# One semaphore each for gate and up weights in a mixture of experts

## The edit

Gate and up weights of each buffer get a semaphore each. A product waits for its own weights just ahead of its first matmul; the wait for both at the head of `gate_up` goes. The branch for more than 128 tokens in an expert still waits for both. Order, transfers and matmuls stay.

```diff
-gu_ld0 gu_ld1 dn_ld0 dn_ld1 ...
+g_ld0 g_ld1 u_ld0 u_ld1 dn_ld0 dn_ld1 ...
...
                     sp.wait_ge(g_used[b], i + (NBODY * l + 1))
-                    sp.dma_start(wg[b], wg_d[e]).then_inc(gu_ld[b], 16)
+                    sp.dma_start(wg[b], wg_d[e]).then_inc(g_ld[b], 16)
                     sp.wait_ge(gu_used[b], i + (NBODY * l + 1))
-                    sp.dma_start(wu[b], wu_d[e]).then_inc(gu_ld[b], 16)
+                    sp.dma_start(wu[b], wu_d[e]).then_inc(u_ld[b], 16)
...
                     def gate_up(i, b, n):
                         e = i * 2 + b
-                        pe.wait_ge(gu_ld[b], i * 32 + (32 * (NBODY * l + 1)))
                         pe.wait_ge(q["st_ready"], e + 1)
                         pe.wait_ge(q["act_ready"], e + 2)
 
                         def half(r):
 
                             tok = hTg[b][:, :, CAP * r:CAP * r + CAP]
-                            for w, col in ((wg[b], 0), (wu[b], 256)):
+                            for w, ld, col in ((wg[b], g_ld[b], 0), (wu[b], u_ld[b], 256)):
+                                pe.wait_ge(ld, i * 16 + (16 * (NBODY * l + 1)))
                                 for k in range(KD):
```

More of the change, by code:

```diff
@@ L88 @@
 w_free rt_mm rt_pad rt_part rt_sig rt_gates h_rows hr_mm col_ld
-gu_ld0 gu_ld1 dn_ld0 dn_ld1 g_used0 g_used1 gu_used0 gu_used1 dn_used0 dn_used1
+g_ld0 g_ld1 u_ld0 u_ld1 dn_ld0 dn_ld1 g_used0 g_used1 gu_used0 gu_used1 dn_used0 dn_used1
 moe_x mrow_z zero_st pos_mm pos_ready
@@ L107, in build @@
         ada_ld, in_ld = (s["ada_ld0"], s["ada_ld1"], s["ada_ld2"], s["ada_ld3"]), (s["in_ld0"], s["in_ld1"])
-        gu_ld, dn_ld = (s["gu_ld0"], s["gu_ld1"]), (s["dn_ld0"], s["dn_ld1"])
+        g_ld, u_ld, dn_ld = (s["g_ld0"], s["g_ld1"]), (s["u_ld0"], s["u_ld1"]), (s["dn_ld0"], s["dn_ld1"])
         g_used = (s["g_used0"], s["g_used1"])
@@ L722, in gate_up @@
                             if c == 0:
-                                pe.wait_ge(gu_ld[b], i * 32 + (32 * (NBODY * l + 1)))
+                                pe.wait_ge(g_ld[b], i * 16 + (16 * (NBODY * l + 1)))
+                                pe.wait_ge(u_ld[b], i * 16 + (16 * (NBODY * l + 1)))
                             pe.wait_ge(q["act_ready"], base + (t + 1))
```

## The program it belongs to

```python
def moe(h, router_w, router_b, w_gate, w_up, w_down):
    ...
    _, idx = lax.top_k(jnp.where(in_group, sel, -jnp.inf), TOP_K)      # TOP_K = 2
    ...
    gates = jnp.sum(jax.nn.one_hot(idx, N_EXPERTS, dtype=jnp.float32) * w[..., None], axis=-2)
    hid = jnp.einsum('bld,edf->blef', h, w_gate)     # w_gate: 16 x 1024 x 512
    up = jnp.einsum('bld,edf->blef', h, w_up)        # w_up:   16 x 1024 x 512
    act = jax.nn.silu(hid) * up * gates[..., None].astype(h.dtype)
    return jnp.einsum('blef,efd->bld', act, w_down)  # w_down: 16 x 512 x 1024
```

## Where the time went without the edit

| what | value |
|---|---|
| median of 3 runs | 1154.86 us |
| profiled execution: its own time, its span | 1153.16 us, 1151.5 us |
| PE (matmul) busy | 992.7 us, 86% |
| expert products L775 (gate, up), busy | 152.2 + 139.7 us |
| expert products L807 (down), busy | 136.0 us |
| idle of PE ahead of L775 until up weights landed | 43.5 us, 13 times |
| each expert weight transfer | 2,048 KB, 17.0 to 18.7 us from issue to landing |
| expert weights, transfers in all | 96 |

### One profiled run, no edit

The page is one execution under the profiler, slowest core; times in us unless marked ns, Lnnn a source line. Parts: engine busy times, 40 slices in busy tenths (PEclk is TensorE's granted clock), DMA queues, the critical chain, the costliest instruction groups (busy, mean ns, idle before and its releaser), DMA issues.

```text
span 1151.5 us, 15091 instructions
## 1 busy us (share of the span) xinstructions
PE 992.7 (86%) x5288; PEld 529.8 (46%) x5289; DVE 395.0 (34%) x842; ACT 239.4 (21%) x462; POOL 118.2 (10%) x185
## 2 busy tenths in 40 slices
PE   5998999888998699997789879996968987999782
PEld 1343555435455454544344445553445544654440
DVE  4623300545746341111101564477261211101108
ACT  1320110100514301010001141892142100011102
POOL 5040600020000011000001230000000000000120
PEclk9999999998998889998999889998979989999997
DMA  9989680447664579999999672121083999999993
GB/s 328 408 249 336 209 252 2 164 148 293 223 216 161 207 268 410 410 413 414 414 414 412 251 255 77 69 74 73 1 336 111 411 412 413 412 393 406 412 410 127
DMA packets 118744, 316.48 MB, mean 275 GB/s; under 512 B 8649, under 2 KB 9834, under 8 KB 112476
## 3 DMA queue, kind: packets, MB, share of 16 engines
q1 hardware_dynamic: 105584, 286.32, 64.6%
q0 software_dynamic: 10336, 27.44, 7.4%
q10 hardware_dynamic: 2764, 1.92, 0.6%
HBM read 300.35 MB, written 15.31 MB: 274 GB/s over the span
## 4 chain that ended last, share of the span: by engine, by line
PE 62%; DMA 15%; DVE 8%; ACT 5%; SPq 4%; issue 3%; DVEq 2%; POOL 0%; ACTq 0%; POOLq 0%
PE ps L524 22%; PE ps L775 18%; DMA W<-in_moe_w_up 9%; PE ps L683 8%; PE ps L807 6%; DMA W<-in_ada_w 2%; PE ps L707 2%; SPq L333 2%; PE ps L554 2%; PE ps L541 2%; SPq L338 1%; DMA mods<-in_ada_w 1%; DMA W<-y_rows,row_i 1%; DMA y_rows<-h 1%; ACT hT L1134 1%
## 5 line engine op out<-in xcount | busy, mean ns | idle before, releaser
L524 PE MATMUL ps<-hT,W 128*128 128x384 f32 (+1 forms) x596 | 197.8, 491 | 3.0 <-ACT hT L1134 3.0
L775 PE MATMUL ps<-W,h 128*64 128x256 f32 x1280 | 152.2, 400 | 20.8 <-DMA W<-in_moe_w_up 19.7
L775 PE MATMUL ps<-W,hT 128*64 128x256 f32 x1152 | 139.7, 404 | 32.1 <-DMA W<-in_moe_w_up 23.8
L524 PEld LDWEIGHTS ps<-hT,W 128*128 128x128 f32 x596 | 112.4, 190 | 87.5 <-issue 9.6
L807 PE MATMUL ps<-W,mods 128*64 128x512 f32 x608 | 136.0, 592 | 0.0
L775 PEld LDWEIGHTS ps<-W,h 128*64 128x64 f32 x1280 | 95.5, 144 | 73.7 <-issue 33.3
L775 PEld LDWEIGHTS ps<-W,hT 128*64 128x64 f32 x1152 | 86.6, 146 | 81.5 <-issue 45.8
L1643 DVE TENSOR_TENSOR mods<-mods,ps 128x256 f32<-128x256 f32 x38 | 15.5, 420 | 270.9 <-ACT mods L1189 270.2
L683 PE MATMUL ps<-W,hT 128*128 128x512 f32 x192 | 87.4, 613 | 10.3 <-DVE hT L1883 9.2
L807 PEld LDWEIGHTS ps<-W,mods 128*64 128x64 f32 x608 | 43.4, 137 | 74.4 <-issue 70.1
L683 PEld LDWEIGHTS ps<-W,hT 128*128 128x128 f32 x192 | 36.9, 196 | 58.3 <-issue 56.7
(11 more groups left out here) (297 smaller groups left out, 964.6 us busy)
## 6 DMA issues: line engine op xcount, KB each, us to landing
W<-in_moe_w_gate SPq DMA_DIRECT2D x32, 2048.0 KB, 17.0
W<-in_moe_w_up SPq DMA_DIRECT2D x32, 2048.0 KB, 18.5
W<-in_moe_w_down SPq DMA_DIRECT2D x32, 2048.0 KB, 18.7
mods<-in_ada_w SPq DMA_DIRECT2D x30, 1024.0 KB, 5.1
W<-in_ada_w SPq DMA_DIRECT2D x18, 1024.0 KB, 9.5
W<-in_a_in_w SPq DMA_DIRECT2D x6, 2048.0 KB, 12.7
W<-in_c_in_w SPq DMA_DIRECT2D x4, 2048.0 KB, 8.3
mods<-mod_rows POOLq DMA_DIRECT2D x4, 1024.0 KB, 9.1
```

Source lines behind the costliest of these rows:

```text
L524: last = nc.tensor.matmul(out, a, b, start=(i == 0), stop=(i == len(pairs) - 1))
L775: last = nc.tensor.matmul(ps[64 * fh:64 * fh + 64, B_GU[r], col:col + 256], tok[:, k, :], w[:, k, 256 * fh:256 * fh + 256], start=(k == 0) ...
```

## Expected

The weight stream, 413 to 414 GB/s, was taken as the bound where the change acts. Gains 4.5 + 1 + 3 = 8.5 us, less about 0.5 for the clock: 1154.9 - 8 = 1147 us, range 1142.5 to 1152.5.

## Timing with the edit

The kernel now needs 0.57% less time.

The changed kernel takes 1148.87 us, the median of 5 runs (1146.59 to 1150.18), beside 1155.28 us of the kernel before in the same comparison: ratio 0.9943, 95% interval 0.9928 to 0.9958, so 6.4 us are saved. A second comparison on another chip gave 1149.02 against 1153.58 us, ratio 0.9959 (0.9943 to 0.9975), 4.6 us.

The account below looks back on a forecast made before the run.

Parts of the forecast that it names:

- idle time in mid-stream: Middle of the weight stream: an earlier gate product only moves TensorE's idle time and gains nothing.
- Layer 0, forecast at 4.5 us: End of layer 0: gate product begins some 5.1 us sooner, counted 4.5 us; stores, gathers and next layer follow.
- Layer 1, forecast at 4 us: Layer 1: 1 us where the weight stream starves a little, plus 3 us at the layer's end.
- the starved stream: Layer 1, 393 against 413 GB/s over 40 us, 1.9 us: earlier TensorE recovers perhaps 1 us.
- the tail: End of layer 1: up half ends near 1097.5, down weights land 1098.4; about 4 us, counted 3 after stores' loss.
- The clock, forecast as a loss of 0.5 us: TensorE's clock rises later when the product is cut in two: about 0.5 us off the saving.
- The slower outcome that was feared: Both layers' tails: low clock stretches the 8.85 us products by 3 us each, about 1158 us; chance of slower 0.03.

## Review

### Why the prediction came out right in its total, and not in its terms

The forecast was 1147 us, 8 us saved, within 1142.5 to 1152.5. The kernel took 1148.87 us and saved 6.4 us, and 4.6 us in a second comparison.

**The main cause is that gate products start before the up weights land.** With two semaphores but both waits ahead of the first product, the kernel took 1157.52 us against 1153.12 us of the kernel before, and 1156.75 against 1153.58 us with the waits in the other order; with the waits placed as in the change it took 1149.02 us against 1153.58. The same semaphores with and without the early product are 7.7 us apart on one chip (1156.75 to 1149.02), more than the 4.6 to 6.4 us against the kernel before, since two waits ahead of the first product (the double wait) cost something of their own (below).

**That idle time in mid-stream only moves, and gains nothing there, held.** The weight stream moved 414 GB/s in the middle of layer 0 before and after. The 43.5 us of waits for up weights became 21.2 us, and 17.9 us of waits for down weights and 8.9 us for gate weights appeared, 48.0 us in all.

**Layer 0, forecast at 4.5 us: the start was right, the step that failed is that stores, gathers and sums would follow it.** TensorE reached the last of its three two-pass down products 4.4 us sooner in the profile of the change (167.8 against 172.1 us from the first one). The sums behind it came only 1.6 us sooner (205.2 against 206.8 us). First the last stored expert's down product had to wait 0.97 us for its own weights, which the stream brings no earlier; then the gathers took 10.0 us to the first sum in place of 8.6. This layer's stream ran full before and after (420 and 410 GB/s from 643 to 648 us) and no byte was taken out, so its traffic, the gathers with it, ended near 650.5 us before and near 648.8 us after, an estimate from the rates between 648 and 652 us (266 and 81 GB/s); 1.8 us of that the changed trace had gained before its first early product. In all seven profiles of kernels with every transfer in place, first gather to first sum took 9.9 to 11.0 us in a layer with early products and 6.7 to 8.6 us in one without. With the last two down transfers of each layer left out of the changed kernel it took 6.9 and 6.6 us, and the sums of layer 0 came 3.0 us sooner (202.2 against 205.2 us). In the kernel before, leaving them out brought these sums no sooner (206.7 against 206.8 us), as they then waited for the last expert's product. The Trainium skill says in "DMA: Bandwidth & Descriptors", section "Issuing engines are not separate DMA queues", that transfers started by different engines run on the same DMA engines and interleave; the traces agree (10.0 and 10.2 us with the last weights still to come, 6.9 and 6.6 us without).

**Layer 1, forecast at 4 us (1 from the starved stream, 3 from the tail): about twice too high.** From the first down product of the layer to its first sum the kernel before took 225.7 us, the three profiles with early products there took 223.6, 225.6 and 223.5 us: 2.1 us less in the first, 1.5 by their mean. A mean over all kernels gives 3.8 us, but most of those that it counts from carry the double wait. The 1 us from the starved stretch came in two of the three profiles (414 and 413 GB/s against 393) and not in the third (395 GB/s), where TensorE's product behind the wait ran in part at the low clock (12.27 in place of 10.58 us). In the tail the up half was to end near 1097.5 us and the down product to begin at 1098.4; they came at 1093.6 and 1093.4 us, which with the 4.4 us by which this trace was ahead at the first down product of layer 1 is 1097.9 and 1097.8. So the tail's product was forecast to within a microsecond and was 4.7 us earlier, but from the first gather to the first sum it took 10.2 us in place of 7.0: 3.2 us given back, where 1 us had been allowed for stores.

**The clock, forecast as a loss of 0.5 us, was a gain: that step had the wrong sign.** It was thought that a product cut in two would keep TensorE at its low clock longer. In fact the one wait of up to 5.7 us became pieces of at most 2.6 us, and the granted clock rose from 0.91 to 1.00 between 500 and 560 us and from 0.89 to 0.98 between 895 and 972 us; busy time of TensorE fell from 992.7 to 979.6 us at the same number of matmuls. It rose in the layer that had the early products: from 500 to 560 us it was 0.97 to 1.00 in the three profiles with them in layer 0 and 0.90 or 0.91 in the four without, from 895 to 972 us 0.98 in the three with them in layer 1 and 0.89 to 0.93 in the four without. Before, a single-pass product took 8.81 us after 5.10 us of idle time and 8.85 after 5.67; after, most took 3.67 + 3.67 us. Much of that busy time was saved where the stream is the bound; what it is worth in the total no run shows. The slower outcome that was feared, 3 us more in each tail, did not come: the up half in layer 1's tail did run partly at the low clock in one profile (5.36 in place of 3.67 us), 1.7 us more, and at its full 3.67 us in the other. The Trainium skill, in "TensorE: Matmul & The Clock Gate", section "HAM oscillation — how this bites in real kernels", describes kernels whose matmul bursts start at the low clock each round because the wait for data between them is long; before the change the trace agrees in part (8.81 us after some waits, where 7.13 us is the product at a granted clock of 1.00, and 7.13 us after others), and shorter waits took most of it away.

**The total was right in part by luck.** Layer 0 was put 3 us too high and layer 1 some 2 us, and the clock had the wrong sign. Of the 6.6 us between the two profiles, layer 0 gave 1.6, the mixer behind it 0.9 and layer 1 2.1 us; 1.8 us stood there before the first early product. The second comparison, with 4.6 us saved, gives little more than half of the 8 us.

**What was not foreseen: the mixer behind layer 0.** The change moves nothing there, and yet the mixer took 251.3, 251.4 and 251.7 us in the three kernels with the double wait in layer 0, 249.8 us in the kernel before, and 248.9, 249.8 and 248.6 us with the early products in layer 0. In the 35 us ahead of the first down product of layer 1 the granted clock was 0.85, 0.90, and 0.91 or 0.92. With the last down transfers left out of the kernel before it was 0.92 too, and 248.0 us, so the early products are not needed for it. By the means the double wait costs 2.4 us here beside the kernels with early products, and of a saving against the kernel before 0.7 us is left. It goes with the clock, and what sets it there was not isolated.

**Open:** two waits ahead of the first product cost 4.4 and 3.2 us against one, in two comparisons whose intervals exclude zero. In back-to-back work they cost nothing (68.0 us for the same stretch in layer 1). Where the cost stands is seen: 1.5 us in the mixer, and behind the two-pass products that follow a wait. In layer 1 these took 15.35, 15.72 and 16.93 us against 14.03 us with one wait, the stream behind them ran at 379, 370 and 364 GB/s against 393, and the layer took 228.1, 228.8 and 229.4 us against 225.7. In layer 0 they took 15.72, 16.56 and 16.96 us against 15.34. The low clock lasts longer there, for a reason that no run shows. It also means that early products in one layer alone, with the double wait in the other, stood at the time of the kernel before (0.9999 and 0.9996): one layer's gain was cancelled by the other's double wait.

### What to carry to other kernels

When matmuls wait on one semaphore for two transfers in a row, give each its own and wait just ahead of its first use: it costs nothing in traffic, and even where the stream is the bound it shortens what stands behind the last transfer. Count the gain at the end of the stage and not at the engine: 4.4 us of TensorE became 1.6 us of the stage, since the gathers then run against the rest of a stream that ends no earlier. To judge a change of waits, also build the kernel with the new semaphores and the old order; here that control (two semaphores, both waited for ahead of the first product) was 3 to 4 us above the kernel before, and without it each layer's part would have looked like nothing.

### What the hardware showed that was not expected

- Idle time of 2.85 us ahead of the same two-pass product was followed by 14.03 us of work in one kernel and 16.93 us in another. At 1.00 granted clock the product is 14.03 us, so the rest is time at the lower of the two levels. In the kernel before a single-pass product took 8.75 us after 2.12 us of idle time and 7.13 us after 3.03 us: the length of one gap does not settle what follows.
- In the changed kernel a gather of the same rows took 6.6 us to the first sum (6.9 in layer 0) with the last two weight transfers left out and 10.2 us (10.0) with them. The row store ahead of it held the gathers of the kernel before for 6.78 us with these transfers and 2.79 us without them in layer 1, but for 5.46 and 4.93 us in layer 0.
- Time at the low clock reached the DMA stream. In layer 1 a product that TensorE does behind a wait is followed by work without a gap, and each buffer comes free when that work is through. Where TensorE needed 10.58, 12.27, 14.03, 15.35 and 16.93 us for it behind the landing of its weights, the stream then moved 414, 395, 393, 379 and 364 GB/s from 1020 to 1060 us.
- Mean granted clock and time went together only in part: in the profiled runs 0.937 and 0.939 for the two with the double wait in both layers (1157.2 and 1154.3 us), 0.941 before (1151.5), 0.958 and 0.959 with the change (1147.2 and 1144.9), but 0.952 and 0.951 with early products in one layer alone at 1151.4 and 1151.8 us, the time of the kernel before.
